# One program for mixer and conveyor, routings beside mixer items, and sample tokens as spare columns

**Profile.** The page is one execution under the profiler, slowest core; times in us unless marked ns, Lnnn a source line. Parts: engine busy times, 40 slices in busy tenths (PEclk is TensorE's granted clock), DMA queues, the critical chain, the costliest instruction groups (busy, mean ns, idle before and its releaser), DMA issues.

```text
span 3199.2 us, 53172 instructions; the slowest of 8 cores (3186.1 to 3199.2 us)
## 1 busy us (share of the span) xinstructions
PE 2506.4 (78%) x15488; PEld 1353.6 (42%) x15488; DVE 1656.8 (52%) x4922; ACT 935.0 (29%) x1949; POOL 395.4 (12%) x103
## 2 busy tenths in 40 slices
PE   1542555655642378999999999999999999999985
PEld 0220222322321134555555555555555555555553
DVE  2431444444434776765766666666666675642111
ACT  2321333333330133322322332332332332332111
POOL 1000000000002222202202202202202202200000
PEclk9665777777766579999999999999999999999999
DMA  8497889989841498766766766766666766666698
GB/s 153 73 117 121 123 141 146 128 145 147 117 114 53 127 271 258 216 204 206 222 201 211 217 206 209 218 205 204 217 208 208 218 206 204 204 203 210 213 282 275
DMA packets 301043, 591.89 MB, mean 185 GB/s; under 512 B 61952, under 2 KB 67232, under 8 KB 296112
## 3 DMA queue, kind: packets, MB, share of 16 engines
q1 hardware_dynamic: 291664, 510.89, 51.4%
q0 software_dynamic: 9104, 77.60, 20.3%
HBM read 627.73 MB, written 107.41 MB: 230 GB/s over the span
## 4 chain that ended last, share of the span: by engine, by line
PE 58%; DMA 5%; DVE 2%; POOL 1%; issue 1%; SPq 0%; ACT 0%; DVEq 0%; ACTq 0%; POOLq 0%
PE p_Acc L973 28%; PE p_A L961 27%; DMA s_UTb<-UTs 5%; PE p_Wp L939 3%; POOL s_Ge L1246 1%; DVE s_hb L1200 0%; DVE s_Sb L1098 0%; DVE s_Bb L1073 0%; SPq L913 0%; ACT s_HT L1052 0%; DVE s_Sb L1088 0%; DVE s_v L1093 0%; DVE s_v L1105 0%; DVE s_Ab L1072 0%; PE p_Wp L949 0%
## 5 line engine op out<-in xcount | busy, mean ns | idle before, releaser
L973 PE MATMUL p_Acc<-s_Vb,s_HT 128*128 128x512 bf16 (+1 forms) x4352 | 1099.5, 383 | 9.4 <-DVE s_hb L1200 9.2
L961 PE MATMUL p_A<-s_XTr,s_UTb 128*128 128x384 bf16 (+5 forms) x6488 | 1037.5, 302 | 71.8 <-DMA s_UTb<-UTs 68.5
L961 PEld LDWEIGHTS p_A<-s_XTr,s_UTb 128*128 128x128 bf16 x6488 | 589.9, 98 | 542.7 <-issue 146.9
L1052 ACT ACTIVATE s_HT<-p_A 128x384 bf16<-128x384 f32 (+5 forms) x811 | 358.8, 442 | 1477.7 <-PE p_A L961 1477.7
L973 PEld LDWEIGHTS p_Acc<-s_Vb,s_HT 128*128 128x128 bf16 (+1 forms) x4352 | 386.2, 97 | 391.4 <-issue 60.2
L1246 POOL TENSOR_TENSOR s_Ge<-s_etile,s_Gd 128x128 f32<-128x128 f32 (+1 forms) x17 | 353.1, 20773 | 1425.9 <-DVE s_Gd L1149 1425.9
L1212 DVE TENSOR_TENSOR s_HT<-s_HT,s_WT 128x384 bf16<-128x384 bf16 (+2 forms) x384 | 129.2, 336 | 435.9 <-ACT s_HT L1052 435.5
L1015 ACT CAST s_WT<-p_Wp 128x512 bf16<-128x512 f32 x516 | 300.1, 582 | 12.2 <-PE p_Wp L939 11.8
L1214 DVE TENSOR_TENSOR s_HT<-s_HT,s_WT 128x256 bf16<-128x256 bf16 (+1 forms) x341 | 88.1, 258 | 398.1 <-ACT s_HT L1052 397.8
L315 PE MATMUL p_T<-s_identb,s_xn_b 128*128 128x128 bf16 (+1 forms) x280 | 34.1, 299 | 234.1 <-DVE s_xn_b L599 136.4
L939 PE MATMUL p_Wp<-s_Ab,s_Bb 128*128 128x128 bf16 x2064 | 204.6, 223 | 8.0 <-DVE s_Ab L1076 5.2
(11 more groups left out here) (153 smaller groups left out, 1818.0 us busy)
## 6 DMA issues: line engine op xcount, KB each, us to landing
s_UTb<-UTs SPq DMA_DIRECT2D x811, 256.0 KB, 3.8
s_Vb<-Vs SPq DMA_DIRECT2D x811, 256.0 KB, 3.5
UTs<-UT POOLq DMA_DIRECT2D x32, 1024.0 KB, 31.2
Vs<-Vv POOLq DMA_DIRECT2D x32, 1024.0 KB, 38.8
Ss<-s_Sst SPq DMA_DIRECT2D x16, 1024.0 KB, 6.8
s_Sb<-Ss SPq DMA_DIRECT2D x64, 256.0 KB, 4.3
s_xt<-xp SPq DMA_DIRECT2D x17, 512.0 KB, 6.4
y_p<-s_ht SPq DMA_DIRECT2D x16, 512.0 KB, 11.7
```

Source lines behind the costliest of these rows:

```text
L961: mm = pe.matmul(A[:, c0:c1], lhsT=UTb[n % NR][:, dc * 128:(dc + 1) * 128], rhs=XTr[:, dc, base + c0:base + c1], start=(dc == 0), stop=(dc ...
L973: mm = pe.matmul(Acc[m % 3][half][0:c1 - c0, :], lhsT=HT[n % 3][:, c0:c1], rhs=Vb[n % NR][:, half * 512:(half + 1) * 512], start=(n == fir ...
L1052: act.activation(out=HT[n % 3][:, c0:c1], in_=A[:, c0:c1], func=AF.Gelu).then_inc(s["gelu"], 1)
```

**Old kernel.**

- median of 3 runs: 3201.93 us (3201.87 to 3280.12)
- profiled execution: 3200.71 us
- its span, slowest core: 3199.2 us (cores 3186.1 to 3199.2)
- TensorE matmul busy: 2506.4 us, 78%
- VectorE busy: 1656.8 us, 52%
- ScalarE busy: 935.0 us, 29%
- GpSimd busy: 395.4 us, 12%
- DMA: 591.89 MB, mean 185 GB/s

**Task.**

```python
xn = rms_norm(x)
q, k, v, u, gv = split(xn @ w_in)            # 1024 -> 512 | 128 | 128 | 512 | 512
attn = sink_attention(rope(norm(q)), rope(norm(k)), v)   # window 128; samples read a cache of 128 rows
gm = gelu(u) * (tril(W_s) @ norm(gelu(gv)) + b_s)        # chunks of 128; a sample row: its own row only
h = x + concat(rms_norm(attn), rms_norm(gm)) @ w_out

def peer_tokens(xn, w_query, sub_keys, expert_u, expert_v):      # xn = rms_norm(h)
    s = einsum('nhpc,hpkc->nhpk', (xn @ w_query), sub_keys)      # 8 heads, 2 halves, 128 keys
    s_top, i_top = top_k(s, 16)
    best, idx = top_k(s_top[..., 0, :, None] + s_top[..., 1, None, :], 16)
    expert = i1 * 128 + i2                                       # 128^2 experts
    g = softmax(best)
    act = gelu(einsum('nhkd,nd->nhk', expert_u[expert], xn))
    return einsum('nhk,nhkd->nd', g * act, expert_v[expert])
y = h + peer_tokens(...)
```

**Modification.** Both phases become one program with one set of tiles at fixed addresses. The sample item is the third of the mixer. From mixer item 5 on, VectorE takes pieces of four routings (subtile 0, sample, 1, 2) between its own instructions, and one-hots of the first two in the last item. Later routings run three windows ahead. The sample tokens are no subtile: they use 16 spare columns beside subtile 0 for the first 43 steps, and beside the last two subtiles at the end. Their result is added in two parts. The weights' tile changes its layout, the four slices of w_query have a tile each, and hb is one buffer.

```diff
+SPOS = 3
+NSUB = NT
+SMP = NT
...
+ORDER = [0, SMP] + list(range(1, NT))
...
+LAST_STEP = first_step(NSUB - 1) + NCH
+RIDER = {0: (240, 256), NSUB: (256, 272), NSUB + 1: (128, 144)}
...
+def token_columns(w):
+    ends = [columns(live(w)[0], w)[0], columns(live(w)[-1], w)[1]] + list(RIDER.get(w, ()))
+    return min(ends), max(ends)
...
+LEAD_PARTS = (2, 0, 2, 2)
+FILL = dict([(i, 1 + i % 2) for i in range(5, NT + 1)] + [(NT + 1, 2)])
...
+def in_parts(main, extra, parts):
+
+    k = 0
+    while next(main, "end") != "end":
+        for _ in range(parts[k] if k < len(parts) else 0):
+            next(extra, None)
+        k += 1
+    for _ in extra:
+        pass
...
         def sync_program(sp):
...
+                if i == SPOS - 1:
+                    sp.wait_ge(s["wc_ps"], 32)
+                    sp.wait_ge(s["ks_st"], 32)
+                    sp.dma_start(out=KSj[0:127, :, :], in_=nk_s[:, 0:127, :].rearrange("b j c -> j b c")).then_inc(s["kv_ld"], 16)
+                    sp.dma_start(out=VSj[0:127, :, :], in_=nv_s[:, 0:127, :].rearrange("b j c -> j b c")).then_inc(s["kv_ld"], 16)
+                    sp.wait_ge(s["qks"], each(SPOS))
...
         def pool_program(pool):
...
+            for q in range(4):
+                pool.dma_start(out=wqT[q][:, :, :], in_=wqT_d[:, q * 4:(q + 1) * 4, :]).then_inc(s[f"wq{q}"], 16)
...
+                if i == 8:
+                    power(0)
+                if i == 11:
+                    power(1)
+                if i == 14:
+                    power(2)
...
         def tensor_program(pe):
...
+            def lead():
+                pe.wait_ge(s["gv_out"], body_items(NT + 1))
+                pe.wait_ge(s["u_out"], body_items(NT + 1))
+                slot_transposes(0)
+                slot_transposes(1)
+                yield
+                for r in range(LEAD_QUADS):
+                    if r == 0:
+                        pe.wait_ge(s["slotT"], 2)
+                    if r >= 2:
+                        pe.wait_ge(s["W_out"], r - 1)
+                    weight_quad(r, Wq[r % 2])
+                    if r % 2 == 1:
+                        yield
+                pe.wait_ge(s["W_out"], LEAD_QUADS)
+                slot_transposes(2)
...
+                if w in RIDER:
+                    c0, c1 = RIDER[w]
+                    lane = 2 if w == 0 else 1
+                    if n == first_step(NSUB):
+                        pe.wait_ge(s["y_add"], 2 * (NSUB - 2))
+                    for half in range(2):
+                        mm = pe.matmul(Acc[lane][half][0:NS, :], lhsT=HT[n % 3][:, c0:c1], rhs=Vb[n % NR][:, half * 512:(half + 1) * 512],
+                                       start=(n in (0, first_step(NSUB))), stop=(n in (first_step(1) - 1, LAST_STEP - 1)))
...
+            in_parts(rest(NT + 1), lead(), LEAD_PARTS)
             pe.wait_ge(s["h"], 2 * (NT + 1))
             scores(NT + 1)
...
         def vector_program(v):
...
+            def fill(k):
+                for _ in range(k):
+                    next(behind, None)
...
+                if w in RIDER:
+                    r0, r1 = RIDER[w]
+                    v.tensor_tensor(out=h[:, r0:r1], in0=h[:, r0:r1], in1=WS[:, n % NCH, :], op=ALU.mult)
+                for c0, c1, s0, s1 in lane_runs(w):
+                    hv = h[:, c0:c1].rearrange("p (s t) -> p s t", t=128)
+                    last = v.tensor_tensor(out=hv, in0=hv, in1=WT[:, s0:s1, n % NCH, :], op=ALU.mult)
+                last.then_inc(s["HT"], 1)
...
+                if i == 5:
+                    behind = itertools.chain(route(0), route(SMP), route(1), route(2))
+                in_step(rest(i), front(i + 1))
+            for _ in behind:
+                pass
+            behind = itertools.chain(onehots(0), onehots(SMP))
+            in_step(rest(NT + 1), iter(()))
+            for _ in behind:
+                pass
+            for w in range(NSUB + 2):
+                hot = onehots(w + 1) if w + 1 < NSUB else iter(())
+                routing = route(w + 3) if w + 3 < NSUB else iter(())
```

More of the change, by code:

```diff
@@ L35, in upto @@
         return 0
-    return halo + prompt * min(i, NT) + (sample if i > NT else 0)
+    return halo + prompt * prompts(i) + (sample if i >= SPOS else 0)
 def each(i):
@@ L44, in body_items, with sub_of, item_of, sub_rows @@
     return upto(i, 0, 1, 1)
+def sub_of(i):
+    return SMP if kind_of(i) == SAMPLE else prompts(i) - 1
+def item_of(m):
+    return SPOS if m == SMP else (m + 1 if m + 1 < SPOS else m + 2)
+def sub_rows(m):
+    return NS if m == SMP else 128
+ORDER = [0, SMP] + list(range(1, NT))
+POS = {m: p for p, m in enumerate(ORDER)}
+QUADS = [sub_rows(m) // 4 for m in ORDER]
+QUADS_BEFORE = [sum(QUADS[:p]) for p in range(len(ORDER) + 1)]
+LEAD_QUADS = QUADS_BEFORE[2]
+def first_step(m):
+    return max(0, -(-128 * m // 3))
+LAST_STEP = first_step(NSUB - 1) + NCH
+RIDER = {0: (240, 256), NSUB: (256, 272), NSUB + 1: (128, 144)}
+def live(w):
+    return [m for m in (w - 2, w - 1, w) if 0 <= m < NSUB]
+def columns(m, w):
+    p = m - (w - 2)
+    return p * 128, p * 128 + 128
+def token_columns(w):
+    ends = [columns(live(w)[0], w)[0], columns(live(w)[-1], w)[1]] + list(RIDER.get(w, ()))
+    return min(ends), max(ends)
+def window_of(n):
+    return max(w for w in range(NSUB + 2) if first_step(w) <= n)
+LEAD_PARTS = (2, 0, 2, 2)
+FILL = dict([(i, 1 + i % 2) for i in range(5, NT + 1)] + [(NT + 1, 2)])
 class Sems:
@@ L59, in in_step, with place @@
         live = [g for g in live if next(g, "end") != "end"]
+def in_parts(main, extra, parts):
[6 more added lines that the diff above has]
+        pass
+def place(nc, start, tiles):
+    out, o = {}, start
+    for name, shape, dt in tiles:
+        o = -(-o // 32) * 32
+        out[name] = nc.alloc_sbuf_tensor_at("s_" + name, list(shape), dt, offset=o)
+        o += int(np.prod(shape[1:])) * (2 if dt == BF16 else 4)
+    return out, o
 def build_nc():
@@ L133, in build_nc @@
[L133 to L215, removed]
-        T1 = T1f[:, :].bitcast(BF16)
-        O = [pst(es, f"O{i}", [128, 512], F32) for i in range(2)]
-        s = Sems(nc, es, [
@@ new lines, in pst @@
+        def pst(name, shape, dt):
+            return top.enter_context(nc.psum_tensor("p_" + name, list(shape), dt))
+        consts = [("identf", [128, 128], F32), ("identb", [128, 128], BF16), ("iotaf", [128, 128], F32), ("iotab", [128, 128], BF16)]
+        early = [(f"wqT{i}", [128, 4, 1024], BF16) for i in range(3)] + [("skT_b", [128, 16, 128], BF16)]
+        sampled = [("KSj", [128, NS, 128], F32), ("VSj", [128, NS, 128], F32), ("KSb", [128, NS, 128], BF16), ("KTs", [128, NS, 128], BF16),
+                   ("VSa", [128, NS, 2, 65], BF16), ("PTs", [128, 128], BF16), ("OsT", [65, 128], F32)]
@@ new lines, in build_nc @@
+        base = -(-nc.sbuf_base // 32) * 32
+        T, o_e = place(nc, base, consts)
+        t, _ = place(nc, o_e, early)
+        T.update(t)
+        t, o_x = place(nc, o_e, sampled)
+        T.update(t)
+        t, o_late = place(nc, o_x, rows_in)
+        T.update(t)
+        t, o_small = place(nc, o_late, rows_late)
+        T.update(t)
+        t, o_win = place(nc, o_small, small)
+        T.update(t)
+        t, o_body = place(nc, o_win, weights_in)
+        T.update(t)
+        t, o_end = place(nc, o_body, body)
@@ new lines, in build_nc @@
+        T.update(t)
+        t, _ = place(nc, o_body + 49152, [("wqT3", [128, 4, 1024], BF16), ("wsT_f", [128, 8, 128], F32), ("mk_f", [128, 3, 128], F32), ("trilf", [128, 128], F32)])
+        T.update(t)
+        o_wt = o_body - 32768
+        T["WT"] = nc.alloc_sbuf_tensor_at("s_WT", [128, 4, NCH, 128], BF16, offset=o_wt)
+        routing_tiles = [(f"Sb{i}", [128, 512], F32) for i in range(4)] + [
+            ("iotai", [128, 128], I32), ("codes", [128, NPAIR], I32), ("v16", [128, 16, 16], F32), ("i16", [128, 16, 16], I32), ("i16f", [128, 16, 16], BF16),
+            ("best", [128, 8, 16], F32), ("pai", [128, 128], I32), ("pbi", [128, 128], I32),
+            ("selP0", [128, 128, 2], BF16), ("selP1", [128, 128, 2], BF16), ("If0", [128, 3, 128], BF16), ("If1", [128, 3, 128], BF16), ("If2", [128, 3, 128], BF16), ("If3", [128, 3, 128], BF16),
+            ("Gd", [128, 128], F32), ("Ge", [128, 128], F32), ("ssum", [128, 8], F32),
+            ("HT0", [128, 384], BF16), ("HT1", [128, 384], BF16), ("HT2", [128, 384], BF16)]
@@ new lines, in build_nc @@
+        T.update(t)
+        assert o <= o_small
+        t, o = place(nc, o_small, [(f"{x}b{i}", [128, 8, 128], BF16) for x in "AB" for i in range(2)] + [
+            ("WS", [128, NCH, 16], BF16), ("slotP0", [128, 3, 128, 2], BF16), ("slotP1", [128, 3, 128, 2], BF16), ("slotPs", [128, 3, 16, 2], BF16)])
+        T.update(t)
+        assert o <= o_wt, (o, o_wt)
+        t, o = place(nc, max(o_wt + 131072, o_end - 9716), [("hb", [128, 1024], F32), ("Vb2", [128, 1024], BF16), ("Vb4", [128, 1024], BF16)])
@@ new lines, in build_nc @@
+        T.update(t)
```

(280 more changed lines are left out.)

592 lines of the change are left out of this document (206 added, 386 removed).

**Effect.** Change in run time: -1.2%.

The changed kernel takes 3162.31 us (median of 4 runs, 3158.72 to 3166.04), against 3201.9 us before: a ratio of 0.9876, 95% interval 0.9851 to 0.9902. It is faster by 1.2%, where 4% was forecast. (Ratios and times here use undisturbed executions alone: with the disturbed ones the kernel before has a median of 3241.02 us, and only one of two executions of the kernel before with loads of 127 and 1 rows, and two of four of the kernel without routing inside items 5 to 16, were undisturbed.)

A forecast was written before the change was run, and what follows sets the result against it. TensorE bounds the conveyor's middle; U and V block arrival paces its first 43-step windows and last two. 3202 - 84 - 84 + 12 + 6 + 3 + 35 = 3090, some -20 for sample waits: 3070 us, range 3020 to 3130.

The forecast's parts named there:

- the one on the mixer's start: Sample item in mid-mixer: cache loads holding SyncE's queue, against weights not waiting for merged keys; 0 net, give or take 30.
- the sample item gone from the end: End of the mixer: the sample item's own waits leave it, some -20 us.
- case for a slower kernel: Mixer: fills delay nearly every item fully (+105 us more), cache loads stall SyncE some 80 us early; about 3255 us.
- The fills: Mixer: some 140 us of VectorE routing over twelve items, most before waits, some on the chain; +3 us an item, +35.
- The handover: Mixer end to first conveyor step: 99 us with two routings shrinks to some 15 for one-hots and last scores; about -84.
- The conveyor: Conveyor steps: 811 become 768, -84 us; sample tokens beside two subtiles +12, first window's clock +6, last rider add and store +3.
- the first window: Conveyor start: the window in which only the 16 sample tokens rode falls away, -84 us.
- the sample's spare columns: Conveyor, 43 steps with sample tokens beside two subtiles: 2.2 us a step against some 1.9, +12 us; hidden beside the last subtile.
- clock: Conveyor's first window, now 144 columns: perhaps partly at the low clock (0.65), +6 us.
- tail: Conveyor's end: the last rider add and store, +3 us.

**Why the prediction was wrong.**

The forecast was 3070 us (3020 to 3130), and 3162.3 was measured. The direction was right and the size off by a factor of three.

**The main cause: the sample item's cache load of 127 partitions.** The changed kernel loads the K and V cache as 127 rows and adds row 127 later, where the kernel before loaded 128 rows at once. The 127-row loads moved at 22 GB/s with 0.07 of the DMA engines busy, and from 240 to 307 us no compute engine had any work. With the two loads issued as 112 and 15 rows and nothing else altered, the kernel took 3080.15 us: 82.2 us less, and 10 us from the forecast. The reverse agrees: the kernel before, with the cache loads of its last item issued as 127 rows and 1, took 3299.6 us, 98 us more, and no cast was under way there. The Trainium skill's page "DMA: Bandwidth & Descriptors", section "Why a DMA increments its semaphore by 16 and not by 1", states the rule: the number of engines is the largest up to 16 that divides the slowest dimension of both source and target, 16 for 128 or 96 partitions and 1 for 127. The traces agree: a DMA share of 0.07 to 0.08 is about one engine in 16.

**The step of the prediction that failed** is the one on the mixer's start. It read "the sample item in the middle, whose cache loads hold the SyncE queue, against weights that come without waiting for the merged keys: 0 net, give or take 30", with -20 us for the sample item gone from the end. Up to h of the third item the measured difference was +50.1 us. It named the right queue and gave the load itself no price: the `0:127` of the diff changes nothing in its sum. Its case for a slower kernel did hold this stall, as "some 80 us early on", but only together with fills that delay nearly every item by their full length. The stall came without them, at 80.6 us. With the loads as 112 and 15 rows this term is -30.4 us (276.3 against 306.8), at the edge of what the prediction allowed. In that kernel and in the kernel before alike, one of the first three items takes some 119 us while the casts fill the DMA, so this cost is no part of the difference.

**The fills were undersized.** Pieces of four routings, placed in VectorE's idle time inside twelve mixer items, were put at +3 us an item, +35 us. The 13 prompt items after the third item took 690.0 us against 621.2 before: +68.9, twice the forecast. With the fills taken out of the version with 112 and 15 rows, these items went back from 53.3 to 47.9 us each, 71 us in all. The 71 us have two parts. One is a wait of 17.6 us for a GpSimd power that was queued behind the casts of item 14, which the prediction did not see: with the power issued an item earlier the kernel took 3060.89 us, 19.3 less. The other is about 4 us an item, among them a like wait of 8.8 us in one item. The idle time was there. That a piece which starts just before VectorE's input is ready delays the chain is a likely reason for the rest, and no run tests it. The sample item gone from the end gave -10.7 us (41.6 against 52.3) where -20 was forecast.

**The handover held.** The two routings between mixer and conveyor go, and some one-hots and the last scores remain: forecast -84 us, measured -69.9 (from 109.2 to 39.3, counted from the last h to the first gelu). The forecast counted from the end of the mixer, 16 us after that h. It left a remainder of some 15 us, and 39 were measured. They are mostly a chain of one-hot products on TensorE and weight copies on ScalarE, and then the last scores. With the four routings put in a row there instead, on the version with 112 and 15 rows, the kernel took 3176.97 us.

**The conveyor held, with errors that offset.** Forecast -63 us (-84 for the first window, +21 for the sample's spare columns, clock and tail), measured -80.9. The dropped window was worth 85.9. The window in which the sample tokens ride beside two subtiles cost +21.9 in place of +12 (2.41 us a step against a guess of 2.2). The conveyor's second window no longer carries the sample tokens (256 columns in place of 272) and gave back 15.6, which was not in the sum. The low clock at the start did not last: 0.95 was granted in the first 84 us, and this window took 1.9 us more than the one of the same 144 columns before, where +6 was forecast.

The sum by measured terms: +50.1 + 58.2 - 69.9 - 80.9 = -42.5 us, which is the difference of the two spans (-42.4) but for rounding. Within the first term the load of 127 partitions stands for 80.6 us.

**What to carry to other kernels.**

When a diff changes the number of partitions of a transfer, cost the transfer anew: 127 partitions took the place of 128 and cost 82 us. A stretch with every compute engine idle and the DMA share near 1/16 (0.07 and 0.08 here) points to one DMA engine at work. An issue that takes tens of us shows that something is held, but not by what: with 112 and 15 rows one still took 64.30 us, and the DMA was full of casts. When pieces are put into an engine's idle time, follow the other engines that a piece depends on: here a power behind four casts on GpSimd made VectorE wait 17.6 us.

**What the runs showed that was not expected.**

- Loads of 127 partitions, in rows of 512 bytes, come at 20 to 22 GB/s in both kernels that have them, with casts ahead or without. By the rule of the Trainium skill's page "DMA: Bandwidth & Descriptors" named above, that is the pace of one DMA engine.
- One slow load holds more than its reader. The 8 KB store issued behind it took 47.88 us of SyncE's queue in the changed kernel, and both the store of h and the next input loads waited for it.
- Row counts of 112 and 15 took 82.2 us off. What is left of the early stall, a wait of 42.3 us, falls where the DMA is full of casts. Whether a larger count such as 120 would do as well was not tried.
- TensorE's granted clock in the first conveyor window was 0.95 in the changed kernel and 0.65 before. In the changed kernel TensorE worked on one-hot products and scores up to the first step, was granted 0.50 (1.2 GHz) from 1100 to 1120 us, and 0.99 (2.4 GHz) from 1140 us on. Before, it had 2.56 us of work from 1000 to 1080 us, was granted 0.64 to 0.67 in each 20 us from 1100 to 1180, and 1.00 only after that. No run separates this from the different work in the two windows.
